# Memory attention with float32 operands rounded to high and low parts, in both layers of a two-block kernel

**Trace summary.** One profiled execution on the slowest core, in us unless ns is written; L12 is line 12 of the kernel. 1 busy time (PEld: TensorE's weight loads), 2 busy tenths in 40 slices (PEclk: granted clock), 3 DMA queues, 4 the chain that ended last, 5 costly groups with the idle time before them and its releaser, 6 DMA issues.

```text
span 1864.3 us, 23620 instructions
## 1 busy us (share of the span) xinstructions
PE 1832.3 (98%) x8424; PEld 1498.0 (80%) x8424; DVE 847.5 (45%) x1494; ACT 734.5 (39%) x1159; POOL 787.5 (42%) x376
## 2 busy tenths in 40 slices
PE   8999999999999999999999999997999899999998
PEld 6877777888888777887888888886888678888887
DVE  5023334443110555543259989946333464455202
ACT  5333333333233565533343243346333364444313
POOL 4443444343444333443444444352444454444442
PEclk9999999999999999999999999998999999999999
DMA  5333333333323323333333433331233323333332
GB/s 169 111 88 91 90 80 79 97 90 90 102 90 107 97 80 91 90 91 90 102 90 101 99 95 83 82 74 51 87 100 102 91 77 92 91 101 92 112 95 97
DMA packets 294605, 174.20 MB, mean 93 GB/s; under 512 B 16400, under 2 KB 282152, under 8 KB 294528
## 3 DMA queue, kind: packets, MB, share of 16 engines
q1 hardware_dynamic: 281408, 165.10, 31.4%
q0 software_dynamic: 2448, 7.93, 1.7%
q10 hardware_dynamic: 10672, 0.14, 0.3%
HBM read 170.95 MB, written 2.20 MB: 93 GB/s over the span
## 4 chain that ended last, share of the span: by engine, by line
PE 94%; DVE 2%; ACT 2%; DMA 1%; issue 0%; POOL 0%; ACTq 0%; DVEq 0%; SPq 0%; POOLq 0%
PE proj L1858 23%; PE proj L1860 23%; PE proj L1859 22%; PE A L1950 1%; PE PV L1983 1%; PE A L2108 1%; PE A L2109 1%; PE A L2110 1%; PE A L2390 1%; PE A L2388 1%; PE A L2389 1%; PE PV L1987 1%; DMA wraw<-w_in 1%; PE A L1956 1%; PE A L1966 1%; PE A L2046 1%
## 5 line engine op out<-in xcount | busy, mean ns | idle before, releaser
L536 POOL TENSOR_TENSOR wlo<-wraw,whi 128x1024 fp32r<-128x1024 f32 (+1 forms) x305 | 724.4, 2378 | 1005.5 <-ACT whi L670 1003.4
L670 ACT ACTIVATE whi<-wraw 128x1024 fp32r<-128x1024 f32 (+1 forms) x304 | 318.5, 1048 | 777.0 <-DMA wraw<-w_in 177.6
L1858 PE MATMUL proj<-Hh,whi 128*128 128x512 f32 x1448 | 581.2, 401 | 0.5 <-DVE uv L1794 0.3
L1860 PE MATMUL proj<-Hh,wlo 128*128 128x512 f32 x1448 | 565.5, 391 | 0.0
L1859 PE MATMUL proj<-Hl,whi 128*128 128x512 f32 x1448 | 564.9, 390 | 0.0
L1858 PEld LDWEIGHTS proj<-Hh,whi 128*128 128x128 f32 x1448 | 272.6, 188 | 61.6 <-issue 4.3
L1859 PEld LDWEIGHTS proj<-Hl,whi 128*128 128x128 f32 x1448 | 272.5, 188 | 59.4 <-issue 5.0
L1860 PEld LDWEIGHTS proj<-Hh,wlo 128*128 128x128 f32 x1448 | 272.2, 188 | 57.9
L1541 DVE SCALAR_TENSOR_TENSOR A<-cin,dwT,A 128x512 f32<-128x512 f32 x232 | 175.1, 755 | 6.8
L1858 PE MATMUL proj<-Oh,whi 128*128 128x512 f32 x256 | 101.1, 395 | 0.7 <-DVE Ol L1341 0.7
L1860 PE MATMUL proj<-Oh,wlo 128*128 128x512 f32 x256 | 99.7, 389 | 0.0
(11 more groups left out here) (436 smaller groups left out, 2799.1 us busy)
## 6 DMA issues: line engine op xcount, KB each, us to landing
wraw<-w_in SPq DMA_DIRECT2D x68, 512.0 KB, 3.8
wraw<-fox_w_in SPq DMA_DIRECT2D x57, 512.0 KB, 3.8
wraw<-ret_w_in SPq DMA_DIRECT2D x44, 512.0 KB, 3.8
wraw<-w_up SPq DMA_DIRECT2D x44, 512.0 KB, 3.9
wraw<-w_out SPq DMA_DIRECT2D x40, 512.0 KB, 4.0
wraw<-w_down SPq DMA_DIRECT2D x22, 512.0 KB, 3.6
wraw<-w_mem_kv SPq DMA_DIRECT2D x16, 512.0 KB, 4.0
wraw<-conv_pw_w SPq DMA_DIRECT2D x8, 512.0 KB, 3.9
```

Source lines behind the costliest of these rows:

```text
L536: pool.tensor_tensor(wlo[s][:, 0:r, :], wraw[s][:, 0:r, :], whi[s][:, 0:r, :].bitcast(F32), ALU.subtract).then_inc(w_lo, 1)
L670: f(whi[s][:, 0:r, :], wraw[s][:, 0:r, :], ACT.Copy).then_inc(w_hi, 1)
L1858: mm(dst, whi[s][:, c, :], xh, start=(first and c == 0), stop=False)
L1860: ins = mm(dst, wlo[s][:, c, :], xh, start=False, stop=(last and c == chunks - 1))
```

**Timings so far.**

- Time: 1863.04 us, median of 3 (1862.6 to 1863.34)
- Profiled execution: 1866.32 us, its span 1864.3 us
- Granted TensorE clock: 0.995 of full speed over the span
- PE busy: 1832.3 us (98%), 8424 matmul instructions
- DVE busy: 847.5 us (45%)
- ACT busy: 734.5 us (39%)
- POOL busy: 787.5 us (42%)
- PE's share of the chain that ended last: 94%
- One 128x512 pass of ACT (`ztanh`): 630 ns, mean of 20

**Computes.**

```python
def mem_cross_attention(q_mem, mem_n, w_kv):
    B, S, _ = q_mem.shape                      # 1, 512
    kv = mem_n @ w_kv
    km, vm = split_cols(kv, [MEM_W, MEM_W])
    q = q_mem.reshape(B, S, N_MEM_HEADS, HEAD_DIM)
    km = km.reshape(B, -1, N_MEM_HEADS, HEAD_DIM)
    vm = vm.reshape(B, -1, N_MEM_HEADS, HEAD_DIM)
    s = jnp.einsum('bshd,bmhd->bhsm', q, km).astype(jnp.float32) / math.sqrt(HEAD_DIM)
    p = jax.nn.softmax(s, axis=-1).astype(vm.dtype)
    return jnp.einsum('bhsm,bmhd->bshd', p, vm).reshape(B, S, MEM_W)
...
        memo = mem_cross_attention(q_mem, mem_n, w_mem_kv[i])
        o = jnp.concatenate([main, memo], axis=-1) * jax.nn.silu(z)
        x = x + o @ w_out[i]
```

**Patch.** The queries, keys, values and probabilities of the memory heads are each kept as a high part (rounded to fp32r by an ACT copy) and a low part (a DVE subtraction). A float32 matmul of the scores becomes three fp32r matmuls (high by high, high by low, low by high) into the same bank, and so does each of the weighted sums. The transposes stay. DVE scales q within its PSUM bank now, and the evacuation of that bank is counted when the low part has been made. The gate of the head before is computed after that scaling. ACT rounds q and k ahead of its second weight piece of the turn, and copies the probabilities before it too. In `wo_turn` the transposes of the probabilities move ahead of the last three chunks of the second product.

```diff
@@ ACT @@
-                        ins = f(probsT[:, j * S:(j + 1) * S], A[j][:], ACT.Copy)
+                        ins = f(pm_high[:, j * S:(j + 1) * S], A[j][:], ACT.Copy)
+                        if j < MT - 1:
+                            ins.then_inc(p_high, 1)
...
+            def mem_high_of(name, i, u, b):
+
+                if b:
+                    act.wait_ge(w_used, PH[name].n(i, 1) + 1)
+                    f(km_high[:], proj[PH[name].bank(1)][:, 0:NMEM], ACT.Copy).then_inc(qk_high_made, 1)
+                else:
+                    act.wait_ge(qk_scaled, FOX_SCALED + (u - HEADS) + 1)
+                    f(qm_high[:], proj[PH[name].bank(0)][:], ACT.Copy).then_inc(qk_high_made, 1)
...
             def z_and_v(name, i, u):
+                if name != "fox":
+                    act.wait_ge(v_turned, u - HEADS + 1)
+                    f(vm_high[:].rearrange("p a b -> p (a b)"), VT[:, 0:NMEM], ACT.Copy).then_inc(v_out, 1)
                 act.wait_ge(evac, PH[name].g(i, 2 if name == "fox" else 3) + 1)
                 f(ztanh[:], z[0][:], ACT.Tanh, scale=0.5).then_inc(z_tanh, 1)
-                if name == "fox":
-                    return
-                act.wait_ge(v_turned, u - HEADS + 1)
-                f(vtok[0][:].rearrange("p a b -> p (a b)")[:, 0:NMEM], VT[:, 0:NMEM], ACT.Copy).then_inc(v_out, 1)
...
-                split(name, i, 1)
+                mem_high_of(name, i, u, 0)
+                mem_high_of(name, i, u, 1)
                 if before == "mem":
                     copy_probsT(u - 1, before)
+                split(name, i, 1)
@@ DVE @@
-                    gate_of(u - 1)
+                    if name == "fox":
+                        gate_of(u - 1)
...
-                stt(qm, proj[ph.bank(0)][:], SCALE, rms[:], ALU.mult, ALU.mult).then_inc(evac, 1)
+                x = proj[ph.bank(0)][:]
+                stt(x, x, SCALE, rms[:], ALU.mult, ALU.mult).then_inc(qk_scaled, 1)
+                if before in ("fox", "mem"):
+                    gate_of(u - 1)
+                dve.wait_ge(qk_high_made, FOX_HIGH + (u - HEADS) * 2 + 1)
+                tt(qm_low[:], x, qm_high[:].bitcast(F32), ALU.subtract).then_inc(evac, 1)
...
-                arrived(name, i, 1)
-                dve.tensor_copy(km, proj[ph.bank(1)][:, 0:NMEM]).then_inc(evac, 1)
+                dve.wait_ge(qk_high_made, FOX_HIGH + (u - HEADS) * 2 + 2)
+                tt(km_low[:], proj[ph.bank(1)][:, 0:NMEM], km_high[:].bitcast(F32), ALU.subtract).then_inc(evac, 1)
+                if before == "mem":
+                    mem_low_probs(u - 1)
...
+                dve.wait_ge(v_out, u - HEADS + 1)
+                tt(vm_low[:].rearrange("p a b -> p (a b)"), VT[:, 0:NMEM], vm_high[:].rearrange("p a b -> p (a b)").bitcast(F32),
+                   ALU.subtract).then_inc(v_low, 1)
...
+            def mem_low_probs(u):
+
+                for j in range(MT):
+                    if j < MT - 1:
+                        dve.wait_ge(p_high, FOX_P_HIGH + (u - HEADS) + 1)
+                    else:
+                        dve.wait_ge(probs_out, u + 1)
+                    at = slice(j * S, (j + 1) * S)
+                    ins = tt(pm_low[:, at], A[j][:], pm_high[:, at].bitcast(F32), ALU.subtract)
+                ins.then_inc(p_low, 1)
@@ PE @@
-                    mm(A[j][:, 0:NMEM], qm[:, j * P:(j + 1) * P], km, start=True, stop=True).then_inc(scores, 1)
+                    to, at = A[j][:, 0:NMEM], slice(j * P, (j + 1) * P)
+                    mm(to, qm_high[:, at], km_high[:], start=True, stop=False)
+                    mm(to, qm_high[:, at], km_low[:], start=False, stop=False)
+                    mm(to, qm_low[:, at], km_high[:], start=False, stop=True).then_inc(scores, 1)
...
-                pe.wait_ge(probs_out, u + 1)
-                if kind == "mem":
-                    pe.wait_ge(v_out, u - HEADS + 1)
+                if kind == "fox":
+                    pe.wait_ge(probs_out, u + 1)
+                else:
+                    pe.wait_ge(p_low, FOX_LOW + (u - HEADS) + 1)
+                    pe.wait_ge(v_low, FOX_LOW + (u - HEADS) + 1)
...
-                        ins = mm(PV[:], vtok[0][:, j, :], probsT[:, j * S:(j + 1) * S], start=(j == 0), stop=(j == MT - 1))
+                        at = slice(j * S, (j + 1) * S)
+                        mm(PV[:], vm_high[:, j, :], pm_high[:, at], start=(j == 0), stop=False)
+                        mm(PV[:], vm_high[:, j, :], pm_low[:, at], start=False, stop=False)
+                        ins = mm(PV[:], vm_low[:, j, :], pm_high[:, at], start=False, stop=(j == MT - 1))
...
+                def last_rows(c):
+                    if c == 5:
+                        turn_probs(u - 1, "mem")
+
                 for b in range(2):
-                    products(name, i, b, b, (Oh, Ol, 0), last=False)
+                    products(name, i, b, b, (Oh, Ol, 0), last=False, each=last_rows if u and b else None)
...
-                if u:
-                    turn_probs(u - 1, "mem")
```

More of the change, by code:

```diff
@@ L168, in build @@
             Ml = sb("Ml", [P, KC, NMEM], F32R, one)
+            with ExitStack() as memory:
+                qm_high, qm_low = (sb(f"qm_{part}", [P, S], F32R, memory) for part in ("high", "low"))
             q = sb("q", [P, S], F32, one)
@@ L173, in build @@
                 r_high = [sb(f"r_high{e}", [P, S], F32R, squared) for e in range(2)]
+            with ExitStack() as memory:
+                vm_high, vm_low = (sb(f"vm_{part}", [P, MT, P], F32R, memory) for part in ("high", "low"))
             vtok = [sb(f"vtok{e}", [P, NT, P], F32, one) for e in range(2)]
             probs = sb("probs", [P, 1280], F32, one)
+            with ExitStack() as memory:
+                pm_high = sb("pm_high", [P, MT * S], F32R, memory)
             probsT = sb("probsT", [P, 1280], F32, one)
-            z = [sb(f"z{e}", [P, S], F32, one) for e in range(2)]
+            z0 = sb("z0", [P, S], F32, one)
+            with ExitStack() as memory:
+                km_high, km_low = (sb(f"km_{part}", [P, NMEM], F32R, memory) for part in ("high", "low"))
+            z = (z0, sb("z1", [P, S], F32, one))
             gate = [sb(f"gate{e}", [P, S], F32, one) for e in range(2)]
@@ L182, in build @@
             ztanh = sb("ztanh", [P, S], F32, one)
+            with ExitStack() as memory:
+                pm_low = sb("pm_low", [P, MT * S], F32R, memory)
             decay = [sb(f"decay{e}", [P, S], F32, one) for e in range(2)]
@@ L191, in build @@
         maskf, acc2 = sq2[:, 0:P], z[0]
-        qm, km = z[1][:, :], vT[:, NMEM:2 * NMEM]
         with ExitStack() as two:
@@ L300, in build @@
         turned, probs_out, pv_done, o_done = sem("turned"), sem("probs_out"), sem("pv_done"), sem("o_done")
+        qk_scaled, qk_high_made, p_high, p_low, v_low = (sem(x) for x in (
+            "qk_scaled", "qk_high_made", "p_high", "p_low", "v_low"))
         v_turned, v_out, z_tanh, gated = sem("v_turned"), sem("v_out"), sem("z_tanh"), sem("gated")
@@ L441, in kept_values @@
             return values[:, 4 * group:4 * group + 4, j * P:(j + 1) * P]
+        FOX_SCALED, FOX_HIGH, FOX_P_HIGH, FOX_LOW = 0, 0, 0, 0
         block = ctx.enter_context(nc.Block())
@@ L1992, in turn_values @@
                 pe.wait_ge(evac, PH[name].g(i, 2) + 1)
-                since(pe, v_out, u - HEADS)
+                since(pe, v_low, FOX_LOW + (u - HEADS))
                 for j in range(MT):
@@ L2144, in _ @@
                 wo_turn("wo0", i, 0)
-            pe.wait_ge(v_out, MEM_HEADS)
+            pe.wait_ge(v_low, FOX_LOW + MEM_HEADS)
             pe.wait_ge(probs_out, HEADS + MEM_HEADS)
@@ L2177, in _ @@
                 wo_turn("wo1", i, 0)
-            pe.wait_ge(v_out, 2 * MEM_HEADS)
+            pe.wait_ge(v_low, FOX_LOW + 2 * MEM_HEADS)
             pe.wait_ge(probs_out, HEADS + 2 * MEM_HEADS)
```

**Forecast.** The prediction took PE (TensorE) to bound the memory turns. From 1863.0 us it took 5.2 us of saved PE time and added 0.8 us of waits, giving 1858.6 us, range 1857.0 to 1861.6.

**Outcome.** Change in run time: -0.35%.

The changed kernel takes 1856.09 us (median of 7, 1855.64 to 1857.78) against 1863.04 us (median of 7, 1861.64 to 1863.34): ratio 0.9965, interval 0.9956 to 0.9975, so 4.7 to 8.2 us less. The profiled execution has a span of 1853.7 us at a mean granted clock of 0.996.

A forecast was written before the change was run, and what follows sets the result against it.

The forecast's parts named there:

- TensorE's saving of 0.65 us a head, 5.2 us: In the memory heads, fp32r products save PE 0.30 us on scores and 0.35 on weighted sums, 5.2 us over eight heads.
- The new wait for the low part of q: At the projection of v, PE waits 0 to 0.3 us a head, perhaps a microsecond in each layer's first turn.
- The term 0.8 us for all waits: Memory turns: 0.8 us added in all for PE's new waits for q's low part, first turns included.
- The rival, 1868.2 us: Memory heads: low parts of q or probabilities stop PE about 1.3 us in each of eight, adding 10.4; slower given 0.06.

**Why the prediction named the right direction and came out 2.5 us too high.**

The forecast was 1858.6 us with a range from 1857.0; 1856.09 us was measured, 0.9 us below the range.

**Main cause of the outcome.** A float32 matmul occupies TensorE longer than three fp32r products of the same size, and TensorE bounds the memory turns: the scores of a head went from 1.74 to 1.52 us, its weighted sum from 1.72 to 1.39 us, an undisturbed turn from 21.25 to 20.57 us. With the float32 matmuls alone put back, everything else of the change kept, the time was 1862.85 us, 0.9996 of before (0.9986 to 1.0006), and the stretch with both memory parts and both output projections grew from 583.2 to 587.8 us. So 4.6 us of that stretch's 5.1 us are the products'. Four kinds of trace of the same stretch show how it comes about: before 588.5 and 588.2 us; with only the last head's transposes moved 586.9; with the low parts made besides, but float32 matmuls, 587.8; with the three products 583.2. These shares hold in that order only, since the products' gain needs the move: with low parts and products but the transposes of the last head in their old place the stretch was 587.2 us and the time 1862.77 us, 0.9998 of before (0.9988 to 1.0007).

The Trainium skill says in "FP8 and Floating Point Precision", section "TensorE Precision Notes", that true FP32 takes 4 passes through the array. The trace agrees: a float32 matmul of 512 columns stands as two instructions and took 0.86 us, 3.8 times the 0.227 us of an fp32r one.

**TensorE's saving of 0.65 us a head, 5.2 us: right.** It was 0.68 us in an undisturbed turn, 5.4 us for eight.

**The new wait for the low part of q, 0 to 0.3 us in a middle memory turn (the second to fourth of a layer) and up to a microsecond in the first one: right in kind, but the sum took too little for it.** It cost 0 to 0.4 us in each middle turn, about 0.9 us in the six of them. The first turns, from the first matmul of the projection of k to the transposes of v, grew from 14.49 us to 15.0 and 14.9 in the first layer and from 11.22 to 11.9 us in the second, 1.1 to 1.2 us together in the two traces of the changed kernel; some 0.2 us of that is a wait for the low part of k at the start of z's projection in the second layer, which nothing had forecast. That makes 2.0 us of new waits, where the sum held 0.8. With two thirds of the products removed as well, PE waited 5.4 us for the low part of q in eight places and 9.0 us came where 15.0 us of products had gone: the hand-over over ACT and DVE is the next bound of these turns, and the changed kernel had reached it, since PE started the projection of v as close behind the low part of q, 0.13 us, in nine of its twelve middle turns as where it is listed as waiting.

**The term 0.8 us for all waits: wrong, since the move of the last head's transposes was not costed, nor any wait of the kernel before that could go.** This is the step that failed. The change also puts these eight transposes ahead of the last three chunks of the second output product, where they stood behind it; the sum held new waits alone and left the first turn of each output projection as it was. Two things there were readable from the trace of before. PE waited 0.7 us in the second layer for the low part of the last head, because DVE's subtraction had begun 0.08 us after POOL's of a weight piece and took 2.85 us in place of 0.69. And ACT's copies of the last head's probabilities ended at 447.52 + 1.09 = 448.61 in the first layer where the weighted sum began at 448.69:

```profile
447.52 1.09 ACT L759 ACTIVATE probsT<-A 128x512 f32<-128x512 f32 x2 [0.96 <-PE A L1971]
...
448.69 1.95 PE L1987 MATMUL PV<-probsT,vtok 128*128 128x512 f32 x4
```

So there was no room for a subtraction of 0.8 us behind them. The move answers both. The transposes come 2 us earlier before the weighted sum, which makes that room. And they stand ahead of the end of the second product, which now ends 0.9 us closer to the weighted sum. That end releases the next weight piece: in both kernels its DMA was issued 0.24 us behind the second product's last matmul (864.61 behind 864.37, and 864.13 behind 863.89), and ACT began to round it 3.8 us later. So ACT began 1.95 us behind the start of the weighted sum in the kernel before and 2.86 us behind it with the move, and POOL's work on the piece no longer met DVE's. With the move alone in the kernel before, the second output stage fell from 92.5 to 91.5 us, and that wait was gone. With the move alone taken out of the changed kernel the time was 1862.77 us and the stretch 4.0 us longer: nearly the whole gain.

Set against the 5.4 us of the undisturbed turns, the stretch's 5.1 us mean that all waits together came to +0.3 us, where +0.8 was put. That is two misses that partly cancel: 2.0 us of new waits, and 1.7 us of old ones that went away, 1.0 us of them by the move and about 0.6 us in the middle turns, which had not all been undisturbed before (21.25 to 21.61 us). That the term looks only half a microsecond off is luck.

The Trainium skill tells in "SBUF — State Buffer", section "SBUF: two separate sides", that DVE and GpSimd share a port pair, that a DVE instruction needs it when it runs in a 2-port perf mode or, against a GpSimd instruction that reads SBUF as POOL's here does, when it has two SBUF inputs, that whichever starts first has the pair for the whole instruction, and that the other blocks. The trace agrees: POOL ran from 869.55 to 871.94, DVE's subtraction of two SBUF inputs from 869.63 to 872.48, which is POOL's end and a little less than its own 0.69 us. In the first layer DVE's subtraction began first, at 451.87, and kept its 0.69 us, and POOL's, 0.13 us behind it, took 2.81 us in place of 2.38. The cast of 0.43 us, which has one SBUF input, took 2.30 and 2.62 us beside POOL; that it runs in a 2-port mode no row shows.

**The range: too narrow below.** With the products and the waits as measured, the sum is 1863.0 - 5.4 + 0.3 = 1857.9 us, inside the range. What then remains to 1856.09 us, 1.8 us, is not explained by any stage that was touched. Part of it is the luck of seven runs: a second measure of the same kernel gave 1857.35 us, inside the range, and the measured interval, 4.7 to 8.2 us, holds the 5.1. But not all: single runs of the kernel before lay between 1859.1 and 1866.7 us (49 runs, mean 1863.3), those of the changed kernel between 1855.0 and 1858.5 us (12 runs, mean 1856.6), and 6.7 us between the means leave 1.6 us outside the touched stretch. Of these, some 0.35 us are outside the span of the core (the time exceeded the span by 2.3 us in the mean before, by 2.0 us in the changed kernel). The stretch behind the touched stages took 914.7 and 912.3 us in two traces of before, 910.6 and 912.8 us in two of the changed kernel, and 911.0 to 913.3 us in those of the four others. Part of that scatter can be named. In four of eight traces the granted clock fell to 0.50, 1.2 of 2.4 GHz, for 3.4 us in the convolution's projection, and the time from that projection to the next was 156.0 to 156.1 us with it, 154.5 to 154.6 us without. PE had been idle for 2.0 to 2.1 us just ahead of that projection, but so it had in all eight traces. The stretch at half clock came with the kernel before in one of two traces and with the changed one in one of two. Whether the change makes it rarer stays open, as does the rest.

**The rival, 1868.2 us, by 1.3 us of waiting in each of eight heads:** it did not come about; the new waits were 0.25 us a head in the mean. But its mechanism is close: with the transposes in their old place PE waited for the low probabilities in both output stages (1.6 us) and for the last head (1.2 us), and the gain was gone.

**What to carry to other kernels.**

Where TensorE is the bound and runs float32 matmuls, three products of high and low parts are shorter, but only by about a tenth to a fifth (1.52 for 1.74, 1.39 for 1.72 us); what decides is whether the low parts, with their trip over ACT and DVE, are ready in time. A list of waits can miss that: a start that follows its operand by the same distance in every turn is a wait too. So cost every line of the diff that moves work, also when it adds and removes none: a small move may clear a wait that the list of waits of the kernel before already shows, or be what keeps a new one away. An instruction that takes several times its usual length in the trace is worth a look at what POOL did meanwhile.

**What the runs showed of the hardware.**

A short wait of PE costs more than its entry in the list of waits. In the first layer's first turn 0.27 us were listed for the low part of q. The projection of v began 0.43 us later behind that of k than before, and its first three products took 0.46 us, from 357.52 to 357.98, where three of that size take 0.36; the turn grew by 0.52 us. In the second layer's, 0.17 us were listed and these two parts were 0.33 and 0.1 us. The rest of that turn's 0.66 us stands where z's projection starts, at 778.84, right behind the low part of k (ready at 778.79); the list of PE has no entry for it, only the weight load (PEld) has one of 0.17 us.

One execution's trace was up to 2.4 us off another of the same kernel in stages that were not touched (914.7 and 912.3 us). The cut by stages repeated within 0.4 us in the touched stretch, while whole spans of the same kernel differed by 2.5 and 2.8 us.
